# A second mixer with its in-projection jobs, convolution and SSD products in another order

## The edit

The dt products go ahead of the in-projection, and the softplus with them. The jobs run in the order 0, 1, 4, 5, 6, 7, 2, 3 in two PSUM banks, with S5 products between them. ScalarE computes the first tap of the convolution as it copies a job out, and VectorE the other three between S5 groups 1 and 2; the convolution's bias goes into the SiLU. The SSD's segment products follow the last job, its transposes and the other products come later, and the S5 output products are issued term by term over the four column groups. The out product takes the S5 rows first, in two parts, with the sums of the SSD's norm between them. Moved blocks whose text stays the same are left out here.

```diff
@@ -269,13 +269,13 @@
...
         d1 = Region(ring_flat[:, 2 * SLOT + 2048:4 * SLOT])
-        seg_in = d1.take(NC, NH, P)
+        seg_in = xs[:, :, :].rearrange("p c (h n) -> p c h n", h=NH)
         lmat = d1.take(NC, NH, P)
         cb = d1.take(NC, 2, P)
         xdt = d1.take(NC, WID)
         b_rows = d1.take(2 * P)
...
-        ssd = d1.take(8, NC * NH)
+        acs_in = ce
+        ssd = turns[:, :, :]
         dt_v, sp_e, sp_w, sp_l, adt, dec_s, a_neg, sp_m = (ssd[:, i, :] for i in range(8))
...
 
...
             pool.nop().then_inc(rot_table, 1)
 
+        IN1_ORDER = (0, 1, 4, 5, 6, 7, 2, 3)
...
                     sp.wait_ge(f_lo, F_STEPS + job - RAW + 1)
                 else:
                     sp.wait_ge(f_done, F_STEPS - 2)
-                sp.dma_start(half, w[:, :, job * T:(job + 1) * T]).then_inc(half_loaded[i], 16)
+                n = IN1_ORDER[job]
+                sp.dma_start(half, w[:, :, n * T:(n + 1) * T]).then_inc(half_loaded[i], 16)
             sp.wait_ge(y_done, 4)
             sp.dma_start(b_in, t["s5_b"].rearrange("a p j n -> p a j n")).then_inc(s5_loaded, 16)
...
             w = t["l1_w_out"].rearrange("(k p) n -> p k n", p=P)
-            sp.wait_ge(dt_done, 1)
+            sp.wait_ge(p1_done, 6)
...
+            def in_tile(at, i):
+
+                n, w = in1_half(at)
+                if i == 0:
+                    if at >= 2:
+                        pe.wait_ge(p1_ready, at - 1)
+                    pe.wait_ge(half_loaded[n], f_loads(F_STEPS + at) if at < 6 else 16)
+                for j in range(KT):
+                    last = pe.matmul(ps[:, 6 + at % 2, i * T:(i + 1) * T], w[:, j, i * P:(i + 1) * P], xn[:, j, :],
+                                     start=j == 0, stop=j == KT - 1)
+                if i == 1:
+                    last.then_inc(p1_done, 1)
+
+            def in_job(at):
+                in_tile(at, 0)
+                in_tile(at, 1)
...
+                z_re_sin, z_im_sin = z_bufs[g % 2]
+                terms = ((c_out[:, 0], z_re_cos), (c_minus, z_im_sin), (c_out[:, 1], z_im_cos),
+                         (c_out[:, 1], z_re_sin))
+                for n, (c_map, part) in enumerate(terms):
+                    for q in range(4):
+                        o = ps[32 * q:32 * q + 32, 4 + g // 2, (g % 2) * T:(g % 2) * T + T]
                         last = pe.matmul(o, c_map[:, 4 * g + q, :], part[:, q, :], start=n == 0, stop=n == 3)
                 last.then_inc(y5_done, 1)
 
...
             pe.wait_ge(s_b2, 16 * 8)
...
             last.then_inc(dt_done, 1)
+            in_job(0)
+            in_tile(1, 0)
+            pe.wait_ge(p1_ready, 1)
+            pe.wait_ge(s5_loaded, 32)
+            bu(0)
+            in_tile(1, 1)
+            in_tile(2, 0)
+            pe.wait_ge(p1_ready, 2)
+            bu(1)
+            in_tile(2, 1)
+            in_job(3)
             bu(2)
...
+            in_job(4)
+            s5_y(0)
+            in_job(5)
+            s5_y(1)
+            in_job(6)
+            in_job(7)
 
             for n in range(4):
                 c, g = divmod(n, 2)
                 pe.wait_ge(seg_ready, c + 1)
...
                 last.then_inc(jobs, 1)
...
+            bu(3)
+            pe.wait_ge(ssd_act, 3)
             last = pe.matmul(ps[:, 6, 0:NH], const("gt"), adt[:, 0:NH], start=True, stop=True)
             last.then_inc(jobs, 1)
...
             pe.wait_ge(seg_ready, 3)
...
+            keep_busy(pe, 5, 6, T)
+            s5_y(2)
+
+            pe.wait_ge(v_done, 4)
+            pe.wait_ge(xc_ready, KT)
...
+            keep_busy(pe, 5, 12, T)
+
+            pe.wait_ge(ssd_act, 8)
...
+            s5_y(3)
+
+            def ssd_out(c):
+                pe.wait_ge(mats1, 2 * c + 2)
                 if c:
...
                 last.then_inc(ssd_y, 1)
...
+            ssd_out(0)
 
             pe.wait_ge(gy_ready, 1)
...
+            pe.wait_ge(ssd_dve, 2)
             pe.wait_ge(s5_loaded, 48)
...
+            ssd_out(1)
+
+            pe.wait_ge(ycd_ready, 1)
+            for s in range(2):
+                pe.wait_ge(loaded[s], 32)
+            pe_out(pe, True, 0, range(8))
             pe.wait_ge(yz_ready, 1)
...
+            pe_out(pe, True, 0, range(8, 16))
             pe.wait_ge(ycd_ready, 1 + WT)
             pe_out(pe, False, 1)
...
+            taps = vec("conv_w").rearrange("p (j i) -> p j i", j=4)
+
+            def copy_job(at):
+
+                job = IN1_ORDER[at]
+                act.wait_ge(p1_done, at + 1)
+                got = ps[:, 6 + at % 2, :].rearrange("p (a n) -> p a n", a=2)
+                if job >= 4:
+                    for a in range(2):
+                        i = 2 * job - 8 + a
+                        act.activation(xc[:, i, :], got[:, a, :], ACT.Copy, scale=taps[:, 3, i:i + 1])\
+                            .then_inc(tap_ready, 1)
+                act.activation(p1[:, 2 * job:2 * job + 2, :], got, ACT.Silu if job in (2, 3) else ACT.Copy)\
+                    .then_inc(p1_ready, 1)
 
             act.activation(a_neg, vec2(("dt_bias", "a_log")), ACT.Exp).then_inc(sp2, 1)
             act.wait_ge(sp1, 1)
             act.activation(sp_e, sp_w, ACT.Exp, scale=-1.0).then_inc(sp2, 1)
             act.wait_ge(sp1, 2)
             act.activation(sp_l, sp_w, ACT.Ln).then_inc(sp2, 1)
...
+            act.wait_ge(rot_table, 1)
+            for at in range(6):
+                copy_job(at)
+            for i in range(KT):
+                act.wait_ge(conv_done, i + 1)
+                act.activation(xc[:, i, :], xc[:, i, :], ACT.Silu, bias=vec("conv_b")[:, i:i + 1]).then_inc(xc_ready, 1)
+            copy_job(6)
+            copy_job(7)
...
+            act.wait_ge(jobs, 10)
+            act.activation(b_rows, ps[:, 2, 0:2 * P], ACT.Copy).then_inc(ssd_act, 1)
...
         def dve_mix1(dve, order):
...
+            dt_start()
+            dt_middle()
+            dt_end()
...
             taps = vec("conv_w").rearrange("p (j i) -> p j i", j=4)
...
+            for tiles in (range(6), range(6, KT)):
+                for back in (1, 2, 3):
+                    for i in tiles:
+                        dve.wait_ge(p1_ready, 3 + i // 2)
+                        dve.wait_ge(tap_ready, i + 1)
+                        x = p1[:, 8 + i, :]
+                        ins = dve.scalar_tensor_tensor(xc[:, i, back:], x[:, 0:T - back], taps[:, 3 - back, i:i + 1],
+                                                       xc[:, i, back:], ALU.mult, ALU.add)
+                        if back < 3:
+                            order.mark(ins)
+                        else:
+                            ins.then_inc(conv_done, 1)
+                    order.join()
+            s5_group(2)
+            s5_group(3)
+
+            for c in range(NC):
+                dve.wait_ge(jobs, 8 + c)
                 dve.tensor_tensor(xdt[:, c, :].rearrange("p (h n) -> p h n", h=NH),
...
+                                  ps[:, c, :].rearrange("p (h n) -> p h n", h=NH),
                                   along(dt_v[:, c * NH:(c + 1) * NH], HD), ALU.mult).then_inc(ssd_dve, 1)
...
+            dve.wait_ge(jobs, 11)
             dve.tensor_tensor(cb.rearrange("p c g n -> p (c g) n"),
...
+                              ps[:, 3, :].rearrange("p (a n) -> p a n", a=4), across(const("le"), 4), ALU.mult)\
                 .then_inc(ssd_dve, 1)
...
+            dve.wait_ge(ssd_act, 5)
+            dve.wait_ge(ssd_dve, 1)
             dve.tensor_tensor(xdec.rearrange("p (h n) -> p h n", h=NH),
                               xdt[:, 0, :].rearrange("p (h n) -> p h n", h=NH),
                               along(dec_s[:, 0:NH], HD), ALU.mult).then_inc(xdec_ready, 1)
+            scale_c()
             dve.wait_ge(ssd_dve, 3)
...
+            def scale_l(c):
+                for g in range(2):
+                    m = lmat[:, c, 4 * g:4 * g + 4, :]
+                    dve.tensor_tensor(m, m, across(cb[:, c, g, :], 4), ALU.mult).then_inc(mats1, 1)
+            scale_l(0)
...
+            scale_l(1)
+
+            dve.wait_ge(glu_sig, WT)
+            dve.tensor_tensor(y8[:, 0:WT, :], y5, tmp1, ALU.mult).then_inc(ycd_ready, 1)
...
+            pool.wait_ge(dt_ready, 1)
+            for c in range(NC):
+                pool.tensor_tensor(seg_in[:, c, :, :], across(const("gt"), NH),
+                                   along(adt[:, c * NH:(c + 1) * NH], P), ALU.mult).then_inc(seg_ready, 1)
+            pool.tensor_tensor(acs_in, across(const("one"), NH), along(adt[:, NH:2 * NH], P), ALU.mult)\
+                .then_inc(seg_ready, 1)
             s5_back(0)
             s5_back(1)
...
             s5_back(2)
             s5_back(3)
```

More of the change, by code:

```diff
@@ L276, in trunk @@
         b_rows = d1.take(2 * P)
-        acs_in = seg_in[:, 0, :, :]
-        ssd = d1.take(8, NC * NH)
+        acs_in = ce
+        ssd = turns[:, :, :]
         dt_v, sp_e, sp_w, sp_l, adt, dec_s, a_neg, sp_m = (ssd[:, i, :] for i in range(8))
@@ L360, in trunk @@
```

(150 more changed lines are left out.)

## The computation

```python
D_MODEL = 1024
BATCH = 1
SEQ = 256
...
def mamba2_mix(p, conv_w, conv_b, dt_bias, a_log, d_skip, norm_w):
    f32 = jnp.float32
    bsz, t, _ = p.shape
    z, xbc, dt = jnp.split(p, [D_WIDTH, D_WIDTH + D_XBC], axis=-1)
    xbc = jax.nn.silu(causal_dwconv(xbc, conv_w, conv_b)).astype(f32)
    xh, bm, cm = jnp.split(xbc, [D_WIDTH, D_WIDTH + D_NGROUPS * D_STATE], axis=-1)
    dt = jax.nn.softplus((dt + dt_bias).astype(f32))
    a = -jnp.exp(a_log.astype(f32))
...
    y = ssd_chunked(xh * dt[..., None], a * dt, bm, cm)
    y = y + d_skip.astype(f32)[None, None, :, None] * xh
    y = y.reshape(bsz, t, D_WIDTH) * jax.nn.silu(z.astype(f32))
    yg = y.reshape(bsz, t, D_NGROUPS, D_WIDTH // D_NGROUPS)
    yg = yg * lax.rsqrt(jnp.mean(yg * yg, axis=-1, keepdims=True) + EPS)
    return (yg.reshape(bsz, t, D_WIDTH) * norm_w.astype(f32)).astype(p.dtype)
...
def odd_layer(x, norm_pre_mix, w_in, s5_p, m2_p, w_out, norm_post_mix,
              norm_pre_ffn, moe_p, norm_post_ffn):
    p = rms_norm(x, norm_pre_mix) @ w_in
    yc = s5_mix(p[..., :C_WIDTH], *s5_p)
    yd = mamba2_mix(p[..., C_WIDTH:], *m2_p)
    y = jnp.concatenate([yc, yd], axis=-1) @ w_out
    x = x + rms_norm(y, norm_post_mix)
    x = x + rms_norm(moe_swiglu(rms_norm(x, norm_pre_ffn), *moe_p), norm_post_ffn)
    return x
```

## The kernel as it stood

| | |
|---|---|
| median of 3 runs | 1640.79 us (1637.59 to 1641.04) |
| the profiled execution: its own time, its span | 1637.14 us, 1635.3 us |
| TensorE matmul busy | 1576.9 us (96%) |
| VectorE busy | 1276.9 us (78%) |
| ScalarE busy | 953.1 us (58%) |
| GpSimd busy | 134.0 us (8%) |
| DMA | 427.70 MB, mean 262 GB/s |

### Profiler output for the unedited kernel

The page is one execution under the profiler, slowest core; times in us unless marked ns, Lnnn a source line. Parts: engine busy times, 40 slices in busy tenths (PEclk is TensorE's granted clock), DMA queues, the critical chain, the costliest instruction groups (busy, mean ns, idle before and its releaser), DMA issues.

```text
span 1635.3 us, 23766 instructions
## 1 busy us (share of the span) xinstructions
PE 1576.9 (96%) x9226; PEld 1300.8 (80%) x9226; DVE 1276.9 (78%) x1072; ACT 953.1 (58%) x758; POOL 134.0 (8%) x87
## 2 busy tenths in 40 slices
PE   8979999999898899999999999999999999999996
PEld 6967589898686657888888888888888888888885
DVE  5954369543549657889889889889889889889888
ACT  6731244333113135768768768768768768777775
POOL 0010089000035110000000000000000000000000
PEclk9996999999999999999999999999999999999998
DMA  8102365556103065999999999999999999999993
GB/s 308 58 3 105 116 222 175 182 181 205 38 1 129 1 228 203 376 342 351 356 365 343 373 356 337 368 358 335 373 356 340 366 356 342 372 360 331 371 368 112
DMA packets 189639, 427.70 MB, mean 262 GB/s; under 512 B 6929, under 2 KB 49041, under 8 KB 175250
## 3 DMA queue, kind: packets, MB, share of 16 engines
q1 hardware_dynamic: 188722, 424.28, 72.5%
q0 software_dynamic: 576, 2.10, 0.4%
q10 hardware_dynamic: 288, 0.59, 0.1%
HBM read 425.89 MB, written 1.05 MB: 261 GB/s over the span
## 4 chain that ended last, share of the span: by engine, by line
PE 87%; DVE 9%; issue 2%; ACT 2%; DMA 0%; DVEq 0%; POOL 0%; ACTq 0%; POOLq 0%
PE ps L2017 38%; PE ps L2009 18%; PE ps L1280 7%; PE ps L1468 3%; PE ps L1268 3%; PE ps L455 3%; PE ps L1978 2%; PE ps L433 2%; PE ps L1994 2%; PE ps L574 2%; DVE split L1241 1%; DVE split L523 1%; DVE ring L1707 1%; PE ps L1496 1%; DVE ring L1790 1%
## 5 line engine op out<-in xcount | busy, mean ns | idle before, releaser
L1893 DVE TENSOR_TENSOR split<-ring,split 128x2048 fp32r<-128x2048 f32 x339 | 775.0, 2289 | 120.6 <-ACT split L1887 120.3
L1887 ACT ACTIVATE split<-ring 128x2048 fp32r<-128x2048 f32 x339 | 649.6, 1918 | 255.2 <-PE ps L2017 156.7
L2017 PE MATMUL ps<-split,xg_parts 128*128 128x512 f32 x2688 | 635.1, 392 | 1.4 <-DVE xg_parts L2174 0.6
L2017 PEld LDWEIGHTS ps<-split,xg_parts 128*128 128x128 f32 x2688 | 500.5, 188 | 106.8 <-issue 5.2
L2009 PE MATMUL ps<-split,ht_parts 128*128 128x512 f32 x1344 | 316.5, 391 | 0.0
L2009 PEld LDWEIGHTS ps<-split,ht_parts 128*128 128x128 f32 x1344 | 250.6, 188 | 51.1
L1241 DVE TENSOR_TENSOR split<-ring,split 128x2048 fp32r<-128x2048 f32 x33 | 95.1, 2887 | 64.6 <-ACT split L1236 64.6
L1236 ACT ACTIVATE split<-ring 128x2048 fp32r<-128x2048 f32 x33 | 63.2, 1915 | 115.3 <-PE ps L1280 75.8
L1280 PEld LDWEIGHTS ps<-xn_parts,split 128*128 128x128 f32 x1056 | 128.0, 192 | 1.2 <-DVE xn_parts L427 0.2
L1280 PE MATMUL ps<-xn_parts,split 128*128 128x256 f32 x1056 | 128.7, 283 | 0.0
L433 PE MATMUL ps<-consts 128*128 128x256 f32 (+1 forms) x212 | 74.5, 508 | 7.5 <-DMA vecs<-vecs_dram 7.5
(11 more groups left out here) (400 smaller groups left out, 1288.1 us busy)
## 6 DMA issues: line engine op xcount, KB each, us to landing
ring<-l_moe_w_gate_dram SPq DMA_DIRECT2D x114, 1024.0 KB, 5.2
ring<-l_moe_w_up_dram SPq DMA_DIRECT2D x113, 1024.0 KB, 5.4
ring<-l_moe_w_down_dram SPq DMA_DIRECT2D x112, 1024.0 KB, 5.5
ring<-l_w_in_dram SPq DMA_DIRECT2D x19, 1024.0 KB, 5.6
ring<-l_ffn_w_gate_dram SPq DMA_DIRECT2D x11, 1024.0 KB, 5.3
ring<-l_ffn_w_up_dram SPq DMA_DIRECT2D x11, 1024.0 KB, 5.2
ring<-l_ffn_w_down_dram SPq DMA_DIRECT2D x11, 1024.0 KB, 4.9
ring<-l_w_out_dram SPq DMA_DIRECT2D x4, 2048.0 KB, 11.3
```

What stands on the lines that cost most here:

```text
L1887: act.activation(split[:, n % 3, 0, :], raw, ACT.Copy).then_inc(hi_ready, 1)
L1893: dve.tensor_tensor(split[:, n % 3, 1, :], raw, split[:, n % 3, 0, :].bitcast(F32), ALU.subtract).then_inc(lo_ready, 1)
L2017: last = pe.matmul(ps[:, 2 + 2 * (u % 2) + (kind == "up"), :], xg_parts[:, a, 4 * half + j, :], w[:, b, j, :], start=half == j == a == b == 0,
```

## On the chip

The edit saved 1.2% of the run time.

The changed kernel takes 1623.98 us (median of 4 runs, 1613.66 to 1626.78) against 1640.91 us before in the same comparison (4 runs, 1637.59 to 1644.37). The ratio is 0.9884, with a 95% interval of 0.9852 to 0.9917: 17 us faster, between 14 and 24. The forecast was 1613 us with a range of 1604 to 1624, so the median lies 0.02 us inside its upper end. The profiled execution took 1622.93 us, its span is 1621.0 us.

What follows compares the result with a forecast made beforehand. TensorE bounds the in-projection, then VectorE's chain; moving convolution and softplus under the in-projection ends the out product near 568 against 599.16, 31 us earlier, less 4 given back: 27 us, so 1613 us, range 1604 to 1624.

Steps and rivals of the forecast that it cites:

- what stays behind the last S5 output product: Mixer's tail: skip and GELU 2.8 us, gated product 8.88, sigmoid and product 2.8, out product 27.75, sums about 1.9.
- The feared drop of TensorE to half clock: Gated and out product: with 18 fillers instead of 60, costing 8.88 + 27.75 us, about 1650 us; chance of slower 0.04.
- the end of the in-projection: TensorE's part, lengthened by dt products, a third S5 input product and two S5 output products, ends near 494.
- The last S5 group: VectorE, after the segment products and last S5 input product: starts near 500 and takes 12 us.
- turning back, SSD scalings and states product: Between last S5 group and last S5 output product: estimated at 9 us, the output product then at 3.
- what the post-norm gives back: Before the post-norm: ScalarE copies three expert weight blocks whose loads wait for the SSD rows; 4 us lost.
- all outside the mixer and the post-norm stays as it was: Rest of the kernel: the expert stage only shifts; no other gain or loss is counted.

## Afterwards

### Why the forecast was right in its direction and too large in its size

**The main cause is that VectorE's work left the stretch behind the in-projection.** That stretch, up to the last S5 output product, fell from 74.5 to 33.6 us, while the in-projection grew from 58.8 to 73.5 us and the rest by 1.7: 24.5 us off the mixer. It was put to the test part by part. With the in-projection jobs in their old order, and so the convolution late, the mixer lost 10.3 of the 24.5 us and the kernel took 1636.22 us, the same as before within its interval. With the dt products, softplus and segment weights late it lost 5.6 us. A part of the gain is TensorE's own: with the S5 output products issued column group by column group the mixer lost 6.7 us. The three add up to 22.6, each known within about 2 us, though single edits need not add. The first taps on ScalarE and the new order of the out product were not taken back alone.

**How far the size was off.** The forecast took 31 us off the mixer and gave 4 back, 27 in all. In the profiles of the two kernels the mixer gave 24.5 us, 5.4 were given back and what was to stay as it was took 4.8 more, which leaves 14.3. The median of 1623.98 us lies 0.02 us inside the forecast's range, and the same kernel took 1626.40 us in a second comparison. So it is luck that the range held; the direction and its cause are not.

**Right: the direction, and what stays behind the last S5 output product.** The forecast had skip, GELU, gated product, sigmoid, out product and the sums inside it at 44 us; they took 44.06. The feared drop of TensorE to half clock over the gated and the out product did not come: the out product ran at a granted clock of 1.00, and the gated product took 8.87 us at 0.81, as it had before the change. At 1.00, in three of the other runs, it took 7.19 us, so half clock over both would by estimate have cost 33 us (twice 7.19 less 8.87, and 27.75) and not the forecast's 8.88 and 27.75.

**Mis-sized: the end of the in-projection.** It was put 70.5 us after the mixer's start (494 less 423.5) and came after 73.5. TensorE stood idle 3.33 us ahead of the second S5 output product, waiting for GpSimd to turn the second group back; that product then took 3.24 us, where the first took 1.93, at a granted clock of 0.57 between 482.80 and 486.00. With GpSimd's products for the second and the fourth group left out, the wait was gone and the in-projection ended after 68.8 us. The last S5 group, put at 76.5 us after the start, came after 79.4. It took 12.9 us where 12 were forecast: one of VectorE's products in it took 2.22 us beside GpSimd's, against 1.23 before.

**Mis-sized: turning back, SSD scalings and states product.** They were put at 9 us and took 11.4 (518.87 to 530.29); with GpSimd's products for the two groups left out they took 6.8. Two products of VectorE run beside GpSimd's and took 3.42 and 3.24 us, against 1.24 each before, and the states product took 2.04 us, against 1.09 before, after TensorE had idled 6.96 us. The granted clock over it and the last S5 output product was 0.53:

```profile
482.80:486.00 3.20, 3.18 (x33) 1.57 (x33) 3.13 (x9) 0.05 (x1) 0.00 (x0) 0.57 1.00 356
...
528.20:533.70 5.50, 5.45 (x38) 2.67 (x40) 2.40 (x4) 1.88 (x2) 0.00 (x0) 0.53 0.01 3
```

The forecast had seen stretched products beside GpSimd in the profile before, but none of its terms says which of the moved products would meet GpSimd's. The convolution was stretched most, to 18.4 us from the 10.1 that it took without GpSimd's products for the second and the fourth group, but that cost little: VectorE then still waited 3.69 us for TensorE ahead of the last S5 group. The Trainium skill, page "SBUF — State Buffer", section "Who interferes with whom", says that a VectorE instruction with two SBUF inputs contends with a GpSimd instruction that reads SBUF, and that one with at most one SBUF input outside the two-port modes does not. The traces agree: the first four products of the second S5 group read one input from PSUM and took 1.22 us each beside GpSimd, just as without it.

**Right in kind, mis-sized: what the post-norm gives back.** The forecast took 4 us; it was 5.4 (31.5 against 26.1 us from the out product's end to the first expert product). The expert loads wait for the SSD rows, and these wait for sums that now stand inside the out product: the loads were issued at 563.09, and ScalarE ended the last of three copies at 575.4, though the first token half of the out product was done near 570.9, sixteen matmul records of 0.43 us before its end at 577.77. With the loads issued at 547.96 the stretch was 27.75 us.

**The step that failed: that all outside the mixer and the post-norm stays as it was.** In the profiles of the two kernels the untouched part ahead of the mixer took 3.1 us longer and the experts 1.7. The first does not come from the change's instructions: over the eight profiles of this study the mixer starts between 418.35 and 430.44 us, with the same program ahead of it, and the kernel before, at 423.47, lies inside. In the earliest and the latest of them the granted clock from 100 to 200 us was 0.93 and 0.80. What makes TensorE's clock differ there was not tried. The second repeats: the seven profiles of the changed kernel and its variants took 1011.6 to 1011.8 us from the first expert product to the end, the one profile of the kernel before 1010.0. Both kernels reach the same point of VectorE's chain 997.3 us after the first expert product; there VectorE stands 2.80 us in the changed kernel and 0.51 in the one before, with no wait that the profile shows. The cause is open. The sum by stages is -24.5 + 5.4 + 1.7 + 3.1 = -14.3 us in the profiles; the medians gave 17 us in one comparison and 12.8 in the other (1639.18 less 1626.40), where 27 were forecast.

### What to carry to other kernels

When one engine's chain follows a stage that another engine bounds, order the bounded stage's jobs so that the chain's inputs come out first: here the order of eight jobs alone was worth 10.3 us of the mixer. Price moved work at the speed that it has beside its new neighbours, look for a row in the profile before where the same two engines overlapped, and count only what lies on the path: VectorE could lose 8.3 us in the convolution and still wait for TensorE, while the 4.2 us that it lost in turning the last group back stood on the path. When a stage gets shorter, check which prefetches were hidden in it: their issue condition may now be what the next stage waits for.

### What the runs showed of the hardware

Where VectorE's products read two inputs from SBUF, they and GpSimd's products took turns, one for one. Of the convolution's 24 products, 20 took 0.48 us each; the four that met GpSimd's four products took 2.56 or 2.57 us, about as long as one of those, which took 2.40 to 2.60 us there, against 2.34 with VectorE idle. So the engine with the short products paid almost alone: the convolution took 18.41 us instead of 10.14. With VectorE's longer products both paid: a turning product took 3.37 us instead of 1.22 and the scan behind it 2.72 instead of 0.69, and GpSimd's two products there 3.41 and 3.32.

Sixteen products, each with 32 output columns (a quarter of the array's 128), took 4.59 us issued one column group after the other, and 1.93 us with the four groups alternating, 2.4 times faster with the same operands. The Trainium skill, page "TensorEngine Tiling (Array Packing)", section "Key Properties", says that tiles operate independently and can run products in parallel; the runs agree, and show that the order of issue decides how much of it is had.
